# A layer step on one core: order of the splits around the first u panel and the MLP's first unit, the opening in smaller pieces, the last addition in PSUM

## The chip, the cores and the metric

One core of one Trainium2 chip. The core has a matrix engine (TensorE, PE; its weight loads are listed as PEld), a vector engine (VectorE, DVE), a scalar engine (ScalarE, ACT), a general engine (GpSimd, POOL), a sync engine that issues transfers (SyncE, SP) and sixteen DMA engines. The metric is device time in microseconds (us) of one execution; less is better.

## The reference

One layer of a hybrid decoder, for a prompt of 512 tokens and for 8 sequences with 4 new tokens each (32 sample rows), width 1024, fp32:

```python
h = _rmsnorm(x, g_mix)
z = h @ w_in                     # u 512 | va 512 | q, k, v 1536 each | gate_a, gate_b 1024 each
u = jax.nn.gelu(u)
va = _rmsnorm(jax.nn.gelu(va), g_v)
a = mix_a(u, va, w_s, b_s)       # causal mixing inside chunks of 128
...                              # q, k normed and rotated
b, kv_states = mix_b(q, k, v)    # three groups of windowed attention; the sample rows read cached keys and values
merged = jax.nn.sigmoid(gate_a) * (a @ w_oa) + jax.nn.sigmoid(gate_b) * (b @ w_ob)
x = x + merged @ w_o
h2 = _rmsnorm(x, g_ffn)
x = x + jnp.square(jax.nn.relu(h2 @ w_ff1)) @ w_ff2
gate = jax.nn.sigmoid(_rmsnorm(x, g_ple) @ w_ple_gate)
x = x + gate * (pe @ w_ple_proj)
```

Outputs are x of the prompt and of the sample rows, the new caches of keys and values, and rows of va.

## The kernel before

The kernel is written engine by engine, each engine's instructions in the order in which they stand, with semaphores between them. No scheduler moves anything.

**Products.** Every fp32 operand is split in a high and a low part: `w_hi` is a rounded copy that ACT makes of the landed weights `w_raw` (lines 750 and 760), `w_lo` is `w_raw - w_hi`, made by DVE (lines 1700 and 1713). Likewise `h_hi` and `h_lo` of the normed activations. A product is three passes, high by high, high by low and low by high (lines 1315 to 1317 and 1341).

**Panels, units, banks.** The weights are loaded in panels of 1 MB, each in two halves of 512 KB (`load_panel` on SP, line 629). A panel gives two or three units; a unit is one accumulation in PSUM that ACT then empties (`evacuate(u)`) or DVE does. Slots of the first stage run through `UNITS`: units 0 to 53 are q, k and v (tokens on partitions), 54 to 59 va, 60 to 63 u (features on partitions, 544 columns for 512 + 32 tokens), then the gates and the output products. Unit u from 60 on uses one of two pairs of PSUM banks, `gm[0:2]` or `gm[2:4]`, by the parity of u, so unit 62 can start when unit 60's pair is empty, and when the split of its panel, number 21, is done. In between the products of a unit PE does the pieces of attention (`between`): scores (line 1502), transposes (line 1440), values (line 1519).

**What an engine does in a slot.** In slot s ACT either splits the next panel ahead of `evacuate(s)` or behind it. `late_split(s)` says behind, for units with `sub == 0` of the kinds in `NATURAL` ("k", "q", "v", "va") or "oa". DVE asks the same function. Slot 60 is the first of panel 20, so there panel 21 is split, ahead of the emptying of unit 60 (`sq` on line 846, `z` on line 847). SP issues in slot order: in slot 59 two broadcasts of 256 KB each, `gv_b` and `bs_b` (lines 705 and 706), then, in slot 60's turn, the two halves of panel 21.

**The opening.** SP loads x tiles 0 and 1 (`xn`, 128 rows of 1024), the first panel, then the rest; ACT's queue loads `g_row` and `ident`. ACT squares tiles 0 and 1 (line 1040), POOL makes the factor, DVE scales the tile (line 1999), PE transposes it into four-block halves (line 1401), ACT copies `h_hi` (line 1047) and DVE subtracts `h_lo` (line 2006). Until then PE runs products on a constant tile (`busy`, line 1561) around the spreading of `g_row` over all rows (line 1568). Unit 3 is the first of panel 1, whose split stands in slot 0, behind `evacuate(0)` and sixteen row squares of unit 0 (line 816).

**The MLP's start.** The MLP has four groups of eight panels, from panel `P_FF`. Later panels of a group use sums of activations and of weights to save a product ("seven products"): ACT multiplies `xT` by its gain (`gain_x`, line 1183, eight blocks `x_gain`), DVE adds pairs (`combine`, line 1771, `xc_sum`), ACT copies `xc_hi` (`combined_hi`, line 1191) and DVE subtracts `xc_lo` (`combined_lo`, line 1778). In the first panel all eight gains and the first two sums' casts stand ahead of `hidden_unit(0)`, which empties the first unit (`z`, line 1169).

**The end.** The last stage has eight blocks m of 128 features. For each, a gate is computed, `x += 0.5 * (tanh + 1) * proj`, then PE transposes the block back to rows (`y_transposes`, lines 1553 and 1556, into `psT[n % 2]` and `psSO`), ACT copies it to `xn` and `xs` (lines 1156 and 1157), and SP stores (lines 720 and 723). Block 7 goes in two halves of 272 columns: DVE lines 2287, 2289 and 2291, ACT's tanh between. Its transposes of two blocks wait for a half each, then one copy of 512 columns (line 1157) and one store of 256 KB from ACT's queue (line 1160).

## Time and profile before

| | |
|---|---|
| median of three runs | 1032.64 us (1032.61 to 1039.87) |
| profiled execution | 1035.18 us |
| its span, first to last instruction | 1033.4 us |
| mean granted clock of PE over the span | 0.997 of full |
| busy: DVE, ACT, POOL | 773.2 us (75%), 518.3 us (50%), 240.7 us (23%) |
| DMA | 195.89 MB, 190 GB/s |

The profile lists every instruction of one execution with its start, duration, line and what ended the idle time ahead of it on its engine. A repeated instruction stands in one row with its count. Durations of neighbouring PE records overlap, since matmuls are pipelined, so how fast PE moves is read from the starts. PEclk is the share of PE's full clock that was granted in a stretch. Lines are those of the kernel before.

### The profile page before, as it was taken

To read this page: it belongs to the slowest core of one execution; us is meant where nothing else is said; L and a number is where in the kernel's file an instruction comes from. 1 tells how busy PE (TensorE), PEld (TensorE's weight loads), DVE (VectorE), ACT (ScalarE), POOL (GpSimd) and SP (SyncE) were. 2 spreads that over 40 slices of the span, in tenths; PEclk is the share of its full clock that TensorE was granted. 3 is DMA by queue.
4 is the path that set the end of the run, shared out by engine and by line. 5 is a ranking of instruction groups with operands and counts; after the bars stand their busy time and mean duration, and the time that the engine had idled before them with its cause. 6 is when DMAs were issued, how large, how long until landed. Compare 5 with 4: busy or idle time off the path is not lost.

```text
span 1033.4 us, 20851 instructions
## 1 busy us (share of the span) xinstructions
PE 1019.3 (99%) x8301; PEld 1005.4 (97%) x8302; DVE 773.2 (75%) x1002; ACT 518.3 (50%) x1253; POOL 240.7 (23%) x381
## 2 busy tenths in 40 slices
PE   9999999999999989999999999999999999999997
PEld 8999999999999989999999989999999999999997
DVE  6679888988999688999673378657846875786553
ACT  6772788559835574352364486314512531453332
POOL 1441233122322003958201210001000100103300
PEclk9999999999999999999999999999999999999999
DMA  6557555777687755776833346645754674573512
GB/s 187 202 184 234 197 178 202 234 235 211 231 246 211 212 200 166 224 217 177 287 126 122 123 143 226 210 153 173 263 196 141 212 246 152 173 254 131 167 49 87
DMA packets 131636, 195.89 MB, mean 190 GB/s; under 512 B 32322, under 2 KB 109474, under 8 KB 129748
## 3 DMA queue, kind: packets, MB, share of 16 engines
q1 hardware_dynamic: 107616, 125.51, 38.3%
q0 software_dynamic: 10560, 63.28, 18.2%
q10 hardware_dynamic: 13364, 5.77, 2.0%
q8 instruction: 66, 1.08, 0.4%
q14 instruction: 30, 0.25, 0.1%
HBM read 185.55 MB, written 62.00 MB: 240 GB/s over the span
## 4 chain that ended last, share of the span: by engine, by line
PE 72%; DVE 11%; ACT 5%; DMA 4%; issue 4%; POOL 3%; SPq 2%; ACTq 0%; DVEq 0%
PE gm L1341 28%; PE gm L1595 7%; PE gm L1315 4%; PE gm L1316 4%; PE gm L1317 4%; PE psSO L1595 4%; PE psT L1595 3%; PE psSO L1643 2%; PE psSO L1341 2%; PE psT L1341 2%; PE psT L1643 2%; POOL kv L2352 2%; DVE kv L1940 2%; DVE acc L1946 2%; DVE w_lo L1700 1%
## 5 line engine op out<-in xcount | busy, mean ns | idle before, releaser
L1315 PE MATMUL gm<-w_hi,h_hi 128*128 128x256 f32 x640 | 186.9, 292 | 1.1 <-ACT z L840 0.5
L1316 PE MATMUL gm<-w_hi,h_lo 128*128 128x256 f32 x640 | 180.6, 282 | 0.0
L1317 PE MATMUL gm<-w_lo,h_hi 128*128 128x256 f32 x640 | 179.9, 281 | 0.0
L1341 PE MATMUL gm<-h_hi,w_hi 128*128 128x272 f32 x624 | 132.6, 294 | 4.1 <-ACT z L847 2.8
L1341 PE MATMUL gm<-h_hi,w_lo 128*128 128x272 f32 x624 | 129.6, 289 | 0.0
L1341 PE MATMUL gm<-h_lo,w_hi 128*128 128x272 f32 x624 | 129.2, 289 | 0.0
L1315 PEld LDWEIGHTS gm<-w_hi,h_hi 128*128 128x128 f32 x640 | 120.6, 188 | 3.5 <-issue 1.0
L1317 PEld LDWEIGHTS gm<-w_lo,h_hi 128*128 128x128 f32 x640 | 121.0, 189 | 0.0
L1316 PEld LDWEIGHTS gm<-w_hi,h_lo 128*128 128x128 f32 x640 | 120.5, 188 | 0.0
L2341 POOL DMA_DIRECT2D out_kvs<-in_cache_kv_w x64 | 35.0, 546 | 345.3 <-PE gm L1341 122.8
L1700 DVE TENSOR_TENSOR w_lo<-w_raw,w_hi 128x1024 fp32r<-128x1024 f32 x76 | 90.6, 1228 | 25.4 <-ACT w_hi L750 24.8
L1341 PEld LDWEIGHTS gm<-h_hi,w_hi 128*128 128x128 f32 x624 | 98.0, 189 | 5.3 <-ACT z L847 3.0
L1341 PEld LDWEIGHTS gm<-h_lo,w_hi 128*128 128x128 f32 x624 | 98.5, 189 | 0.0
L1341 PEld LDWEIGHTS gm<-h_hi,w_lo 128*128 128x128 f32 x624 | 98.0, 190 | 0.0
L750 ACT CAST w_hi<-w_raw 128x1024 fp32r<-128x1024 f32 x76 | 77.1, 1048 | 34.9 <-DMA w_raw<-in_w_in 22.0
L760 ACT CAST w_hi<-w_raw 128x1024 fp32r<-128x1024 f32 x49 | 50.2, 1047 | 84.1 <-PE psSO L1341 28.5
L1341 PE MATMUL gm<-x_hi,w_hi 128*128 128x272 f32 x384 | 80.4, 291 | 0.1
L1341 PE MATMUL gm<-x_hi,w_lo 128*128 128x272 f32 x384 | 79.5, 288 | 0.0
L1341 PE MATMUL gm<-x_lo,w_hi 128*128 128x272 f32 x384 | 79.2, 288 | 0.0
L2352 POOL DMA_DIRECT2D kv<-in_cache_kv_w x128 | 69.4, 705 | 33.3 <-DVE acc L1946 16.9
L1713 DVE TENSOR_TENSOR w_lo<-w_raw,w_hi 128x1024 fp32r<-128x1024 f32 x49 | 59.0, 1221 | 12.0 <-ACT w_hi L760 11.7
L816 ACT ACTIVATE sq<-z 128x64 f32<-128x64 f32 (+1 forms) x240 | 58.6, 245 | 4.1 <-DVE z L1844 2.8
(372 smaller groups left out, 2649.0 us busy)
## 6 DMA issues: line engine op xcount, KB each, us to landing
out_kvs<-in_cache_kv_w POOLq DMA_DIRECT2D x64, 510.0 KB, 4.7
w_raw<-in_w_in SPq DMA_DIRECT2D x60, 512.0 KB, 6.1
w_raw<-in_w_ff SPq DMA_DIRECT2D x36, 512.0 KB, 5.4
kv<-in_cache_kv_w SPq DMA_DIRECT2D x128, 128.0 KB
kv<-in_cache_kv_w SPq DMA_DIRECT2D x64, 256.0 KB
out_kvs<-in_cache_kv_w POOLq DMA_DIRECT2D x32, 508.0 KB, 5.3
w_more<-in_w_ff SPq DMA_DIRECT2D x26, 512.0 KB, 5.7
kv<-in_cache_kv_w POOLq DMA_DIRECT2D x128, 64.0 KB, 3.3
```

The lines of the kernel that those rows point to most:

```text
L750: nc.scalar.copy(w_hi[:, r, hh * 1024:(hh + 1) * 1024], w_raw[:, hh]).then_inc(w_hi_done, 1)
L760: nc.scalar.copy(w_pair(w_hi, PAIRS[p] + n).rearrange("p (k n) -> p k n", k=4), raw(p, hh)).then_inc(w_hi_done, 1)
L816: last = nc.scalar.activation(sq[rows, r, HD * x:HD * x + HD], src[:, HD * x:HD * x + HD], ACT.Square, scale=HD ** -0.5, accum_out=st[at, ...
L1315: nc.tensor.matmul(out, lh, wh, start=k == 0, stop=False)
L1316: nc.tensor.matmul(out, ll, wh, start=False, stop=False)
L1317: last = nc.tensor.matmul(out, lh, wl, start=False, stop=k == KD - 1)
L1341: last = nc.tensor.matmul(pair[:, half, 0:HALF], w, x[:, k0 + k, half * HALF:(half + 1) * HALF], start=first, stop=end)
L1595: last = nc.tensor.matmul(bank[:, 0:HALF], w[wx][:, k], x[xx][:, k], start=start and k == 0 and wx == xx, stop=k == 3 and wx == 1, skip_gr ...
L1643: last = nc.tensor.matmul(banks(u + sub)[:, half, 0:HALF], w, x[:, k, half * HALF:(half + 1) * HALF], start=first, stop=end, skip_group_ch ...
L1700: vec.tensor_tensor(w_lo[:, r, cols], w_raw[:, hh], w_hi[:, r, cols].bitcast(F32), ALU.subtract).then_inc(w_lo_done, 1)
L1713: vec.tensor_tensor(w_pair(w_lo, x).rearrange("p (k n) -> p k n", k=4), raw(p, hh), w_pair(w_hi, x).rearrange("p (k n) -> p k n", k=4).bit ...
L2352: pool.dma_start(dst, src).then_inc(late_landed[n % RING], 16)
```

## The change

**Opening.** `ident` is loaded from SP's queue, behind x tiles 0 and 1 and ahead of panel 0. Tiles 0 and 1 are scaled in two halves of 512 columns each, and their transposes wait for the half. The first panel is split in four quarters instead of two halves, interleaved with the half tiles of `h_hi` and `h_lo`. The warm-up products are 3 + 2 instead of 4 + 5. The split of panel 1 stands behind x tiles 2 and 3, ahead of the sample rows' transposes and of slot 0.

**u panel.** `late_split` is true for slot 60 too, so panel 21 is split behind the emptying of unit 60. The two broadcasts are issued in slot 60, behind panel 21, and have a semaphore of their own, `gates_in`, which only slot 63's scaling of `va` waits for.

**MLP.** In the first panel two of the gains stand between the casts of the two weight halves; `combined_hi(0)`, `combined_hi(1)`, `combined_lo(0)` and `combined_lo(1)` stand behind `hidden_unit(0)`.

**End.** For block 7 DVE computes `xT + 0.5 * proj` beforehand (`y_based`), and per half only `z = 0.5 * tanh * proj`. PE adds the two in PSUM while it turns them to rows, with a fp32 product by `ident` each (ten products instead of the last five transposes), in two different banks for the halves. The last copy goes in two halves of 256 columns, each with its own store of 128 KB, the first from SP, the second from ACT.

```diff
-    return sub == 0 and (kind in NATURAL or kind == "oa")
+    return sub == 0 and (kind in NATURAL or kind == "oa" or s == UNIT["u", 0])
...
+            sp.dma_start(ident[:], t["c_ident"]).then_inc(ident_in, 16)
             load_panel(0)
...
-                if s == 59:
-                    sp.dma_start(gv_b[:], t["g_v"].partition_broadcast(128)).then_inc(const2_in, 16)
-                    sp.dma_start(bs_b[:], t["b_s"].partition_broadcast(128)).then_inc(const2_in, 16)
+                if s == 60:
+                    sp.dma_start(gv_b[:], t["g_v"].partition_broadcast(128)).then_inc(gates_in, 16)
+                    sp.dma_start(bs_b[:], t["b_s"].partition_broadcast(128)).then_inc(gates_in, 16)
...
+                if m1 == KD:
+                    sp.wait_ge(y_first, 1)
+                    sp.dma_start(t["y_prompt"].rearrange("(b p) d -> p b d", p=128)[:, 0:2, cols], xn[:, 0:2, cols]).then_inc(y_stored, 16)
...
-            act.dma_start(ident[:], t["c_ident"]).then_inc(ident_in, 16)
             square_tile(0)
             square_tile(1)
             first_hi(0)
-            tile_hi(0)
+            tile_half_hi(0, 0)
             first_hi(1)
+            tile_half_hi(0, 1)
+            first_hi(2)
+            first_hi(3)
             tile_hi(1)
...
             tile_hi(3)
+            split_hi(1, 1, None)
...
+            def take_last():
+
+                m = KD - 1
+                n, cols = TINDEX[("y", m)], slice(128 * m, 128 * m + 128)
+                act.wait_ge(y_half, 1)
+                nc.scalar.copy(xn[:, 0:2, cols], psT[:, n % 2, 0:256].rearrange("p (a n) -> p a n", a=2)).then_inc(y_first, 1)
+                act.wait_ge(t_ready, n + 1)
+                nc.scalar.copy(xn[:, 2:4, cols], psT[:, (n + 1) % 2, 256:512].rearrange("p (a n) -> p a n", a=2)).then_inc(t_out, 1)
...
+                if p == P_FF:
+                    gain_x(0)
+                    gain_x(1)
                 if p != SEVENS[0] and (after or not new):
                     raw_hi(p + 1, 1)
...
                 if p == P_FF:
-                    for k in range(KD):
+                    for k in range(2, KD):
                         gain_x(k)
-                    combined_hi(0)
-                    combined_hi(1)
                 for sub in range(2):
+                    if p == P_FF and sub:
+                        combined_hi(0)
+                        combined_hi(1)
...
+            def last_sums():
+
+                m = KD - 1
+                n, r = TINDEX[("y", m)], (zc(U_PG + m) - 1) % 2
+                pe.wait_ge(t_out, n)
+                pe.wait_ge(y_based, 1)
+                pe.wait_ge(y_nat, m)
+                for half in range(2):
+                    blocks = [(psT[:, (n + half) % 2, 128 * a:128 * a + 128], slice(128 * a, 128 * a + 128)) for a in (2 * half, 2 * half + 1)]
+                    if half:
+                        blocks.insert(0, (psO[0:NS, 0:128], slice(SEQ, NT)))
+                    early = blocks[:-1]
+                    for out, cols in early:
+                        nc.tensor.matmul(out, xT[:, m, cols], ident[:], start=True, stop=False)
+                    pe.wait_ge(half_x, half + 1)
+                    for out, cols in early:
+                        nc.tensor.matmul(out, z[:, r, cols], ident[:], start=False, stop=True)
...
-            busy(4)
+            busy(3)
...
-            busy(5)
+            busy(2)
...
-                link(vec.scalar_tensor_tensor(out=z[:, r, cols], in0=z[:, r, cols], scalar=1.0, in1=proj[:, m, cols], op0=ALU.add,
-                                              op1=ALU.mult))
-                vec.scalar_tensor_tensor(out=xT[:, m, cols], in0=z[:, r, cols], scalar=0.5, in1=xT[:, m, cols], op0=ALU.mult,
-                                         op1=ALU.add).then_inc(half_x, 1)
+                vec.scalar_tensor_tensor(out=z[:, r, cols], in0=z[:, r, cols], scalar=0.5, in1=proj[:, m, cols], op0=ALU.mult,
+                                         op1=ALU.mult).then_inc(half_x, 1)
```

On ACT, from the end of unit 59 (`sq` from `z`) to the first attention copy `PT` behind unit 60, in the kernel before:

```order
L912 ACTIVATE sq<-z 32x256
L903 ACTIVATE sq<-sq 32x256
L750 CAST w_hi<-w_raw 128x1024 x2
L846 ACTIVATE sq<-gm 128x544
L847 COPY z<-gm 128x544
L966 COPY PT<-psT 128x512
```

and after the change:

```order
L918 ACTIVATE sq<-z 32x256
L909 ACTIVATE sq<-sq 32x256
L852 ACTIVATE sq<-gm 128x544
L853 COPY z<-gm 128x544
L756 CAST w_hi<-w_raw 128x1024 x2
L972 COPY PT<-psT 128x512
```

The two casts of panel 21 have moved from ahead of the emptying of unit 60 (`sq`, `z`) to behind it.

On ACT at the start of the MLP, from the last panel's casts of `w_hi` to the emptying of the first unit (`z`, then `x_hi`, `sqf`; the numbers in names are buffers), before:

```order
L760 CAST w_hi<-w_raw 128x1024 x2
L1183 ACTIVATE x_gain_123<-xT,gcol 128x544 x4
L1183 ACTIVATE x_gain_124<-xT,gcol 128x544 x4
L1191 ACTIVATE xc_hi_115<-xc_sum_121 128x1088
L1191 ACTIVATE xc_hi_113<-xc_sum_122 128x1088
L1169 ACTIVATE z<-gm 128x544
L1171 ACTIVATE x_hi<-z 128x544
L1176 ACTIVATE sqf<-z 128x544
```

and after:

```order
L766 CAST w_hi<-w_raw 128x1024
L1203 ACTIVATE x_gain_123<-xT,gcol 128x544 x2
L766 CAST w_hi<-w_raw 128x1024
L1203 ACTIVATE x_gain_123<-xT,gcol 128x544 x2
L1203 ACTIVATE x_gain_124<-xT,gcol 128x544 x4
L1189 ACTIVATE z<-gm 128x544
L1191 ACTIVATE x_hi<-z 128x544
L1196 ACTIVATE sqf<-z 128x544
L1211 ACTIVATE xc_hi_115<-xc_sum_121 128x1088
L1211 ACTIVATE xc_hi_113<-xc_sum_122 128x1088
L1189 ACTIVATE z<-gm 128x544
```

Two gains stand between the two casts of `w_hi`, and the casts of `xc_hi` stand behind the emptying of the first unit.

On PE at the very end, from the last gate product on, before (the first five transposes are of block 6):

```order
L1354 MATMUL gm<-h_hi,w_lo 128x272
L1553 MATMUL psT<-ident,xT 128x128 x4
L1556 MATMUL psSO<-ident,xT 32x128
L1553 MATMUL psT<-ident,xT 128x128 x4
L1556 MATMUL psSO<-ident,xT 32x128
```

and after:

```order
L1584 MATMUL psT<-ident,xT 128x128 x4
L1587 MATMUL psSO<-ident,xT 32x128
L1602 MATMUL psT<-ident,xT 128x128
L1605 MATMUL psT<-ident,z 128x128
L1607 MATMUL psT<-ident,xT 128x128
L1608 MATMUL psT<-ident,z 128x128
L1602 MATMUL psSO<-ident,xT 32x128
L1602 MATMUL psT<-ident,xT 128x128
L1605 MATMUL psSO<-ident,z 32x128
L1605 MATMUL psT<-ident,z 128x128
L1607 MATMUL psT<-ident,xT 128x128
L1608 MATMUL psT<-ident,z 128x128
```

The five transposes of block 7 are replaced by ten products, of `xT` and `z` with `ident`, and the wait for a half stands inside them.

## Rows read from the trace of the kernel before

**Rows 1.** Page, part 1: engine, busy us (share), instructions.

```profile
PE 1019.3 (99%) x8301; PEld 1005.4 (97%) x8302; DVE 773.2 (75%) x1002; ACT 518.3 (50%) x1253; POOL 240.7 (23%) x381
```

**Rows 2.** Waits of PE: engine line waited for: us, times, longest.

```profile
PE gm L1341 <- ACT z L847: 2.8, 1, 2.8
PE gm L1561 <- POOL V L2326: 1.6, 1, 1.6
PE gm L1341 <- ACT z L1169: 1.2, 1, 1.2
PE psT L1553 <- DVE xT L2291: 1.2, 1, 1.2
...
PE gm L1315 <- ACT z L840: 0.5, 1, 0.5
```

**Rows 3.** Windows table: us, busy of PE, PEld, DVE, ACT, POOL, PEclk, DMA, GB/s.

```profile
364.60:368.10 3.50, 3.24 (x13) 2.93 (x14) 3.47 (x5) 2.45 (x8) 0.00 (x0) 0.52 0.88 258
```

**Rows 4.** Timeline of PE, opening: start, us, line, out<-in xcount [idle <-releaser].

```profile
6.17 2.50 PE L1561 MATMUL gm<-ones 128*128 128x128 f32 x10
8.46 1.66 PE L1401 MATMUL psT<-ident,xn 128*128 128x128 f32 x8
...
10.93 0.38 PE L1315 MATMUL gm<-w_hi,h_hi 128*128 128x256 f32 x1
...
13.10 0.35 PE L1315 MATMUL gm<-w_hi,h_hi 128*128 128x256 f32 x1 [0.48 <-DVE w_lo L1706]
...
16.39 1.04 PE L1401 MATMUL psSO<-ident,xn 128*128 128x128 f32 x8
```

**Rows 5.** Timeline of DVE, opening.

```profile
6.45 2.51 DVE L1999 SCALAR_TENSOR_TENSOR xn<-xn,st,gm 128x1024 f32<-128x1024 f32 x2 [6.45 <-POOL st L2321]
```

**Rows 6.** Timeline of ACT, opening.

```profile
12.54 1.08 ACT L1040 ACTIVATE junk<-xn 128x1024 f32<-128x1024 f32 x1
```

**Rows 7.** Timeline of PE, units 61 and 62.

```profile
353.03 0.41 PE L1341 MATMUL gm<-h_hi,w_hi 128*128 128x272 f32 x2
...
354.61 1.16 PE L1502 MATMUL psSO<-kT,qT 64*128 64x128 f32 x8
...
364.60 0.75 PE L1341 MATMUL gm<-h_hi,w_hi 128*128 128x272 f32 x2 [2.79 <-ACT z L847]
...
367.87 1.26 PE L1502 MATMUL psSO<-kT,qT 64*128 64x128 f32 x8 [0.25 <-ACT psSO L1125]
```

**Rows 8.** Timeline of ACT, ahead of unit 62.

```profile
360.95 1.05 ACT L750 CAST w_hi<-w_raw 128x1024 fp32r<-128x1024 f32 x1 [4.72 <-DMA w_raw<-in_w_in]
```

**Rows 9.** Timeline of SP's DMA queue, the second broadcast.

```profile
348.23 2.25 SPq L706 DMA_DIRECT2D bs_b<-in_b_s  x1
```

**Rows 10.** Timeline of DVE, ahead of unit 62.

```profile
362.03 1.23 DVE L1700 TENSOR_TENSOR w_lo<-w_raw,w_hi 128x1024 fp32r<-128x1024 f32 x1 [5.35 <-ACT w_hi L750]
```

**Rows 11.** Windows table, columns as in rows 3.

```profile
399.00:495.00 96.00, 95.81 (x767) 95.26 (x766) 92.49 (x97) 37.60 (x55) 69.42 (x130) 1.00 0.68 197
```

**Rows 12.** Timeline of ACT, start of the MLP.

```profile
608.37 1.05 ACT L760 CAST w_hi<-w_raw 128x1024 fp32r<-128x1024 f32 x1 [1.91 <-DMA w_raw<-in_w_ff]
609.33 5.22 ACT L1183 ACTIVATE x_gain<-xT,gcol 128x544 f32<-128x544 f32 x8
...
618.13 0.61 ACT L1169 ACTIVATE z<-gm 128x544 f32<-128x544 f32 x1
```

**Rows 13.** Timeline of PE, a product of line 1464 (fp32, four calls).

```profile
397.99 1.05 PE L1464 MATMUL psT<-wsT,va 128*128 128x128 f32 x8
```

**Rows 14.** Timeline of ACT, end.

```profile
1027.73 0.57 ACT L1157 COPY xn<-psT 128x512 f32<-128x512 f32 x1
1029.27 0.58 ACT L1157 COPY xn<-psT 128x512 f32<-128x512 f32 x1 [0.97 <-PE psSO L1556]
```

**Rows 15.** DMA issues: op xcount, KB each, median us to landing.

```profile
out_y_prompt<-xn ACTq DMA_DIRECT2D x1, 256.0 KB, 3.0
...
out_y_sample<-xs SPq DMA_DIRECT2D x1, 64.0 KB, 1.6
```

More of the change, by code:

```diff
@@ L1087, in _ @@
                 evacuate(s)
-                if late_split(s):
+                if late_split(s) and s:
                     split_hi(p + 1, (p + 1) % 2, panel_end(p - 1) if p >= 1 else None)
@@ L1292, in panel_split @@
             def panel_split(p, n, k):
-                if k * n % 1024 == 0:
+                if p == 0 and k % 4 == 0:
+                    pe.wait_ge(first_hi_done, k // 4 + 1)
+                    pe.wait_ge(first_lo_done, k // 4 + 1)
+                elif p == 0 and k % 2 == 0:
+                    pe.wait_ge(w_hi_done, k // 4 + 1)
+                    pe.wait_ge(w_lo_done, k // 4 + 1)
+                elif k * n % 1024 == 0:
                     pe.wait_ge(w_hi_done, 2 * p + k * n // 1024 + 1)
@@ L1398, in x_transposes @@
                     for half in range(2):
+                        if a < 2:
+                            pe.wait_ge(x_scaled if half else x_half, a + 1)
                         for k in range(4):
@@ L1556, in y_transposes @@
                 nc.tensor.transpose(psO[0:NS, 0:128], xT[:, m, SEQ:NT], ident[:]).then_inc(t_ready, 1)
+            def last_sums():
[14 more added lines that the diff above has]
+                        nc.tensor.matmul(out, z[:, r, cols], ident[:], start=False, stop=True)
+                    out, cols = blocks[-1]
+                    nc.tensor.matmul(out, xT[:, m, cols], ident[:], start=True, stop=False)
+                    last = nc.tensor.matmul(out, z[:, r, cols], ident[:], start=False, stop=True)
+                    last.then_inc(t_ready if half else y_half, 1)
             def busy(n):
@@ L1998, in scale_tile @@
                 dve.wait_ge(x_rstd, a + 1)
-                vec.scalar_tensor_tensor(out=v, in0=v, scalar=st[0:rows, 0, a:a + 1], in1=gm[0:rows, 2:4].rearrange("p a n -> p (a n)"),
-                                         op0=ALU.mult, op1=ALU.mult).then_inc(x_scaled, 1)
+                if a < 2:
+                    for half, done in ((0, x_half), (1, x_scaled)):
+                        h = v[:, 512 * half:512 * half + 512]
+                        vec.scalar_tensor_tensor(out=h, in0=h, scalar=st[0:rows, 0, a:a + 1], in1=gm[0:rows, 2 + half],
+                                                 op0=ALU.mult, op1=ALU.mult).then_inc(done, 1)
+                else:
+                    vec.scalar_tensor_tensor(out=v, in0=v, scalar=st[0:rows, 0, a:a + 1], in1=gm[0:rows, 2:4].rearrange("p a n -> p (a n)"),
+                                             op0=ALU.mult, op1=ALU.mult).then_inc(x_scaled, 1)
             def tile_half_lo(a, half):
@@ L2179, in _ @@
                     (take_keys if CHUNKS[n][0] == "keys" else take_values)(n)
-                if late_split(s):
+                if late_split(s) and s:
                     split_lo(p + 1, (p + 1) % 2)
```

64 lines of the change are left out of this document (38 added, 26 removed).

## Prediction

> **What bounds the kernel now.** I read the page first: TensorE (PE) is busy 1019.3 of 1033.4 us [rows 1]. An engine that is busy 99% of the span can be relieved of work or of stalls, and the change takes no matrix product of the layer away, so the next view is the list of what PE waited for. It is short [rows 2]: 2.8 us for a copy `z` on ScalarE (ACT) of line 847, 1.6 for GpSimd's first ones, 1.2 for the first MLP unit's copy (line 1169), 1.2 for the last sum (line 2291), 0.5 for a copy of line 840. Each occurs once, so each has one place in the timeline. Last I read the granted clock around the longest of them: 0.52 of full over the 3.50 us behind the 2.8 us wait [rows 3], so for that stretch PE ran at the lower of its two levels, 1.2 instead of 2.4 GHz. A stall there costs its own length and slow matmuls behind it. The change has four parts, one at each of these places, and the sum goes part by part.
>
> **Opening.** The first eight transposes start at 8.46 and take 1.66 us at the low clock (a set at full clock takes 1.04 at 16.39), the first product starts at 10.93, and PE waits 0.48 us at 13.10 for the second half of `w_lo` [rows 4]. Two things precede 8.46: ten records of warm-up work from 6.17, some 0.23 each, and VectorE's (DVE) scaling of x tile 0, the first half of 2.51 us from 6.45 [rows 4, 5], so until 7.70. After the change four records of warm-up are left there (6.17 + 4 x 0.23 = 7.1) and the first half of tile 0 is scaled after some 0.65 us, at 7.1. Transposes start at about 7.2. They will not all keep that lead of 1.2 us, for DVE has a queue behind them: scaling ends at 8.96 as before, then come four weight quarters and two half tiles of `h_lo`, six pieces of about 0.65 (half of a piece like the 1.25 of [rows 5]), the last at 12.9. The last quarter of panel 0 is then needed by products that stand after 13.10 + 6 x 0.12 = 13.8 in the program of before, and are possible at 12.9: 0.9 earlier. The x tile 2 keeps pace: its squares began at 12.54 behind the four casts of tiles and weights [rows 6], which the earlier transposes move by as much, so its transposes come at about 15.5 instead of 16.39. I take **0.9**; at least 0.4 (the later pieces arrive no earlier than now, only the 0.48 wait goes), at most 1.2. The move of ident's load from ACT's queue to SP's puts it behind two x tiles and ahead of the weights; its landing bounds the same 7.2 and I leave it within these bounds. Unit 3's wait of 0.5 [rows 2] comes from a split of panel 1 that stands on ACT behind a copy and sixteen squares, and has the copy that unit 3 also needs behind it; put ahead of them, it delays neither. That is **0.5**, from 0 to 0.65. Opening: 1.4, from 0.4 to 1.85.
>
> **The u panel.** In unit 61 the six pairs of products ahead of the scores take from 353.03 to 354.61, 1.58 us; in unit 62 they come after an idle 2.79, take from 364.60 to 367.87, 3.27, and the scores behind them are 0.10 longer (1.26 instead of 1.16) [rows 7]. The stop and its slow wake are 2.79 + 3.27 - 1.58 + 0.10 = **4.6 us**. Why it stops: ACT sits idle 4.72 us until the weights of panel 21 land, casts them (360.95), and only behind both casts empties unit 60's bank, on which unit 62 waits [rows 8]. Exchanged, the bank is emptied at about 356, in that idle time. But unit 62 also needs the split itself, so the weights must come earlier too. They are queued behind two broadcasts on SP, of which the second alone holds the queue's issue for 2.25 us [rows 9]; issued ahead of both (0.45 + 2.25), the weights land at least 2.7 us earlier: cast 358.25 to 359.3, `w_lo` (1.23, [rows 10]) until 360.6, before PE wants it at 361.65. The broadcasts' own bytes, 512 KB, no longer share the way, which is more margin. I take the whole 4.6. From below: if the weights land when they do now, DVE's first half is done at 362.03 + 1.23 = 363.26 and PE resumes at 363.35 instead of 364.60: 1.25. The broadcasts' own readers hold nothing up: the first is slot 63's scaling of `va`, behind unit 62 in any case.
>
> What can take from it later: between 399 and 495 DVE is busy 92.49 of 96 us [rows 11], so there it has 3.5 us of slack and PE, shifted forward, runs into it. PE comes forward by 1.4 + 4.6 = 6.0, DVE by the idle 5.35 us that stood before its `w_lo` [rows 10]. The 0.65 between them is lost in whole if every unit of that stretch leans on DVE, not at all if none does; I take half, **0.3**.
>
> **MLP's first unit.** The bank of unit 0 is emptied by line 1169 at 618.13, behind eight gains (5.22 us from 609.33) and two casts of `xc_hi` that wait for DVE's sums [rows 12]. PE waits 1.2 us [rows 2]. With two gains moved into the 1.91 us in which ACT idles ahead of the second weight half [rows 12] and the casts put behind the unit, the copy starts when six gains are done: 609.33 + 6 x 0.65 = 613.3. That is 4.8 us earlier than 618.13, so the wait goes whole: **1.2**, at least 0.8 if the casts, now later, hold up a later panel, at most 1.5.
>
> **The tail.** Now: DVE writes z, then x; five transposes; ACT copies 0.58 us at 1029.27 [rows 14] and issues the last store, 256 KB, which takes 3.0 us to land [rows 15]. After: one DVE operation fewer per half, but ten additions on PE in place of the last transposes. A fp32 product of 128 x 128 leaves two records per call and eight records start within 1.05 - 0.27 = 0.78 us, 0.112 each [rows 13]; ten calls are 20 x 0.112 = 2.24. They start only when block 6's copy has freed the second bank, at about 1028.35 (that copy runs 0.57 us from 1027.73 [rows 14]), and end at 1030.6, where the transposes now end before 1029.27. The last copy is 256 columns instead of 512, about 0.4 between half of 0.58 and the whole: it ends at 1031.0 against 1029.85, 1.15 later. Its store is 128 KB: between 1.6 us at 64 KB and 3.0 at 256 KB [rows 15], about 2.1, 0.9 less. Sum: **0.3 longer**, from 0.5 shorter (PE passes overlap with the wait and the store is as short as 64 KB) to 1.2 longer (the store as long as now).
>
> The row of line 1464 shows two records for a fp32 product [rows 13], and 2.24 us rests on it. By the Trainium skill, "FP8 and Floating Point Precision", section on TensorE's precision notes, true fp32 takes four passes through the array; by that ten additions would be 4.5 us and the tail 2.5 longer. No row here shows four, so the row decides.
>
> **Sum.** -1.4 - 4.6 + 0.3 - 1.2 + 0.3 = **-6.6**. The profiled execution took 1035.18 us for its span of 1033.4; the median of the three runs, 1032.64, is 2.5 lower, and the terms are stalls that any execution has, so I take them off the median: 1026.0 (and 1028.6 for a profiled one).
>
> **Rivals.** (1) *DVE gives the u panel's gain back*. DVE's loads of cached keys and values come by their own queue; if those and not the split set DVE's pace after 366, DVE stays where it is and PE meets it before 495: of the 6.0 us, what exceeds 3.5 of slack [rows 11] is lost, 2.5 instead of 0.3. Against it: DVE's 5.35 idle us end with the split, not with a load. 1032.64 - 4.4 = 1028.2. (2) *The weights of panel 21 land no earlier*, since other loads share the way: 1.25 instead of 4.6, and the 0.3 is not lost. 1032.64 - 3.55 = 1029.1. For it: nothing shows which packets filled the way; against: 2.7 us of issue are gone from ahead of them. (3) *The tail is dearer than a store saves*, 1.2 instead of 0.3: 1026.9. (4) *The clock rises later in the opening*. PE does eight records fewer of warm-up, and the first transposes are at the low level [rows 4]. At that level the same products take about twice the time (3.27 instead of 1.58, [rows 3, 7]), so each us by which the full clock comes later costs 0.5. A delay of 3 us: 1.5, hence 1027.5. This is also the way to the other side: from a delay of 13.2 us on (13.2 x 0.5 = 6.6) the kernel is slower than before, and 20 us would give 1036.0. Against it stands that from 7.2 on PE has as much to do as now.
>
> **Chances.** Forecast 0.54 (its own range 1024.8 to 1027.1), rival 1 0.14, rival 2 0.09, rival 3 0.08, rival 4 0.10, of which 0.02 lie above 1032.64; 0.05 for more than the sum (every part at its upper end: 1.85 + 4.6 + 1.5 + 0.5 = 8.45, so 1024.2, less if DVE's stretch gains too). A range of 1023.6 to 1029.6 holds all but the slow end of rival 4, a tenth of rivals 1 and 2 each, and unknown more on both sides: about 0.85. About 1%, 10.3 us, is what a measurement of this kernel can tell from no change. Only a gain beyond all upper bounds would pass it on one side (0.03), only a clock that stays low for some 34 us on the other (0.02): within 1% 0.95.
>
> **What would show it.** Opening: first transpose at 7.2, first product some 0.5 earlier, unit 3 without a wait. The u panel: `z` of line 853 ahead of the casts on ACT, weights landing before 358.3, no PE wait of over 0.3 us there and a granted clock of 1.00 throughout 361 to 368. MLP: no wait on line 1189. Tail: ten additions in 2.2 us, the last store issued at about 1.2 us later relative to block 6's transposes. I am wrong if new PE waits on DVE of over 1 us stand between 399 and 495, if the opening's full clock comes past 12, or if the tail's additions show four records each.

## The result and the profile after

| | before | after |
|---|---|---|
| median, executions measured together | 1036.69 us of 15 (1032.23 to 1040.69) | 1030.22 us of 15 (1027.27 to 1033.68) |
| ratio after to before, 95% interval | | 0.9943 [0.9926, 0.9959] |
| second measurement, after / before | 1035.57 of 16 | 1029.31 of 8, 0.9935 [0.9914, 0.9955] |
| profiled execution, its span | 1035.18, 1033.4 | 1032.49, 1030.7 |
| TensorE busy | 1019.3 us (99%) | 1019.2 us (99%) |

The change makes the kernel 0.57% faster, 4.2 to 7.7 us of 1036.7; the forecast was 6.6 us. The time itself, 1030.22, lies above the forecast range of 1023.6 to 1029.6. So the difference came out near the forecast and the time did not. Part of that nearness is luck: the terms as measured below add up to 4.45 us, and the rest is not explained.

What PE waits for after the change (engine, line waited for, us in all, times, longest), where [rows 2] stood before:

```profile
...
PE gm L1371 <- DVE w_lo L1753: 1.6, 1, 1.6
PE psSO L1535 <- ACT psSO L1139: 1.4, 1, 1.4
PE psT L1602 <- ACT xn L1170: 1.1, 1, 1.1
PE gm L1621 <- DMA g_row<-in_g_mix: 1.0, 1, 1.0
PE psT L1473 <- ACT prob L1132: 0.9, 1, 0.9
...
```

The wait on a copy `z` of 2.8 us is gone, and so are those of lines 1169 and 840. In place of the first stand 1.6 us for `w_lo` and 1.4 for `psSO`, and 0.9 us for `prob`, which was not there; the shorter warm-up waits 1.0 us for `g_row` instead of 0.5. At the end the additions wait 1.1 us for block 6's copy (line 1170), about as long as the last transposes waited for the last sum.

The opening, PE, the same columns as [rows 4]:

```profile
7.25 1.94 PE L1434 MATMUL psT<-ident,xn 128*128 128x128 f32 x8
...
10.55 0.56 PE L1345 MATMUL gm<-w_hi,h_hi 128*128 128x256 f32 x1
10.91 0.41 PE L1346 MATMUL gm<-w_hi,h_lo 128*128 128x256 f32 x1
11.13 0.41 PE L1347 MATMUL gm<-w_lo,h_hi 128*128 128x256 f32 x1
11.34 0.41 PE L1345 MATMUL gm<-w_hi,h_hi 128*128 128x256 f32 x1
```

The transposes start at 7.25 instead of 8.46, as forecast, and the first product at 10.55 instead of 10.93. But the products start 0.21 us apart until 12.2 (here at 10.91, 11.13 and 11.34), where in the kernel before they started 0.12 apart from 11.15 on: the lower level lasts longer in this execution.

Around unit 62, ACT, SP's queue and PE, where [rows 8], [rows 9] and [rows 7] stood:

```profile
356.31 0.60 ACT L852 ACTIVATE sq<-gm 128x544 f32<-128x544 f32 x1
356.81 0.59 ACT L853 COPY z<-gm 128x544 f32<-128x544 f32 x1
361.10 1.05 ACT L756 CAST w_hi<-w_raw 128x1024 fp32r<-128x1024 f32 x1 [3.71 <-DMA w_raw<-in_w_in]
363.41 1.05 ACT L756 CAST w_hi<-w_raw 128x1024 fp32r<-128x1024 f32 x1 [1.26 <-DMA w_raw<-in_w_in]
...
366.01 0.59 ACT L1139 CAST psSO<-masks 128x512 f32<-128x512 bf16 x1
```

```profile
341.96 5.96 SPq L643 DMA_DIRECT2D kv<-in_cache_kv_w  x6
347.97 2.42 SPq L631 DMA_DIRECT2D w_raw<-in_w_in  x2
350.43 3.50 SPq L708 DMA_DIRECT2D gv_b<-in_g_v  x1
```

```profile
363.55 0.49 PE L1371 MATMUL gm<-h_hi,w_hi 128*128 128x272 f32 x2 [1.58 <-DVE w_lo L1753]
...
366.65 1.16 PE L1535 MATMUL psSO<-kT,qT 64*128 64x128 f32 x8 [1.36 <-ACT psSO L1139]
```

ACT empties unit 60 at 356.31 to 357.40, in what was idle time. The weights of panel 21 are issued at 347.97, 2.5 us earlier than before (350.51), and land when they did: the casts start at 361.10 and 363.41, against 360.95 and 362.48. So PE waits for the split instead of the emptying, 1.58 us, and then 1.36 for the scores' mask `psSO`, which ACT writes only behind its second cast. The granted clock stays at 1.00 all the same, where [rows 3] show 0.52 before (columns as there):

```profile
363.55:368.00 4.45, 3.08 (x22) 2.75 (x23) 3.47 (x3) 4.42 (x11) 0.00 (x0) 1.00 0.88 243
```

The MLP's first unit and the end (ACT, then PE, then ACT's store):

```profile
606.95 3.95 ACT L1203 ACTIVATE x_gain<-xT,gcol 128x544 f32<-128x544 f32 x6
610.80 0.61 ACT L1189 ACTIVATE z<-gm 128x544 f32<-128x544 f32 x1
```

```profile
1024.80 0.49 PE L1602 MATMUL psT<-ident,xT 128*128 128x128 f32 x2 [1.07 <-ACT xn L1170]
1025.12 0.39 PE L1605 MATMUL psT<-ident,z 128*128 128x128 f32 x2
1025.35 0.39 PE L1607 MATMUL psT<-ident,xT 128*128 128x128 f32 x2
1025.57 0.39 PE L1608 MATMUL psT<-ident,z 128*128 128x128 f32 x2
1025.88 0.41 PE L1602 MATMUL psSO<-ident,xT 128*32 128x128 f32 x2
1026.22 0.49 PE L1602 MATMUL psT<-ident,xT 128*128 128x128 f32 x2
1026.64 0.41 PE L1605 MATMUL psSO<-ident,z 128*32 128x128 f32 x2
1026.97 0.49 PE L1605 MATMUL psT<-ident,z 128*128 128x128 f32 x2
1027.30 0.39 PE L1607 MATMUL psT<-ident,xT 128*128 128x128 f32 x2
1027.52 0.39 PE L1608 MATMUL psT<-ident,z 128*128 128x128 f32 x2
```

```profile
1028.35 0.39 ACTq L1181 DMA_DIRECT2D out_y_prompt<-xn  x1
```

The first MLP unit is emptied at 610.80, 7.3 us earlier than [rows 12] show, of which 1.7 are the lead that the kernel had by then (the table below). At the end the ten additions run from 1024.80 to about 1027.9, 3.1 us, and the last store is issued at 1028.35.

To follow the lead through the kernel I took the start of the same PE instruction in each trace and the time between two such starts. The marks are the products that start at 28.39 (unit 3), 361.40 (the last pair ahead of unit 62), 399, 473, 610, 622, 660 and 1026 us in the kernel before. Times in us; the last column ends with the span. The experiments of the next section are in it.

| kernel | to 28.39 | to 361.40 | to 399 | to 473 | to 610 | to 622 | to 660 | to 1026 | to the end |
|---|---|---|---|---|---|---|---|---|---|
| before | 28.39 | 333.00 | 37.62 | 73.96 | 136.99 | 11.99 | 37.99 | 366.00 | 7.41 |
| after | 27.41 | 334.16 | 36.12 | 73.97 | 136.65 | 10.53 | 37.56 | 365.99 | 8.28 |
| after, second trace | 27.72 | 332.27 | 32.88 | 74.13 | 137.44 | 10.53 | 37.56 | 366.00 | 8.28 |
| opening alone | 28.33 | 333.22 | 34.78 | 74.13 | 138.57 | 10.95 | 38.00 | 366.00 | 7.40 |
| u panel alone | 28.73 | 332.58 | 32.88 | 74.35 | 137.63 | 11.82 | 37.98 | 366.00 | 7.39 |
| MLP alone | 29.64 | 333.12 | 35.82 | 74.26 | 140.00 | 10.53 | 37.56 | 366.01 | 7.39 |
| end alone | 28.92 | 333.96 | 37.50 | 73.96 | 138.01 | 12.06 | 37.98 | 366.00 | 8.30 |
| split order only | 28.69 | 332.06 | 33.64 | 73.97 | 137.20 | 11.79 | 37.99 | 365.98 | 7.39 |
| broadcasts only | 29.13 | 332.81 | 34.83 | 73.97 | 138.98 | 11.89 | 38.01 | 365.99 | 7.39 |
| old warm-up | 27.88 | 332.32 | 32.88 | 73.96 | 136.84 | 10.53 | 37.56 | 366.00 | 8.29 |
| two stores | 27.28 | 333.08 | 34.08 | 73.96 | 138.79 | 10.53 | 37.56 | 366.00 | 7.46 |
| early panel | 27.21 | 331.70 | 32.88 | 74.14 | 139.70 | 10.53 | 37.56 | 366.01 | 7.39 |
| ob order | 27.15 | 332.59 | 33.26 | 74.03 | 137.32 | 10.53 | 37.56 | 365.99 | 8.30 |
| all together | 28.17 | 332.75 | 32.88 | 73.97 | 136.77 | 10.53 | 37.56 | 365.98 | 6.14 |

Some columns are the same to 0.1 us wherever the code is the same (to 660, to 1026, the end), and the one to 473 to 0.4. Others differ between traces of the same code in that stretch: to 399 it takes 34.8 to 37.6 with the order of before, to 610 136.7 to 140.0 whatever the kernel, to 361.40 331.7 to 334.2, the opening varies by 1.2 and the stretch to 622, with the MLP of before, by 1.1. The executions of the kernel before spread over 8.5 us; these stretches are where the traces let such a spread arise.

### The profile page after: what moved, and what is told of

It reads as the page before. It is cut to its first block, busy times and chain, and to the rows that moved or that the text cites. A ratio compares the mean times of both kernels' runs of the same rounds, so it can differ in the third digit from the quotient of the medians.

```text
span 1030.7 us, 20873 instructions
## 1 busy us (share of the span) xinstructions
PE 1019.2 (99%) x8308; PEld 1005.8 (98%) x8309; DVE 772.3 (75%) x1005; ACT 518.4 (50%) x1256; POOL 241.1 (23%) x381
## 4 chain that ended last, share of the span: by engine, by line
PE 79%; DVE 9%; SPq 4%; DMA 3%; ACT 3%; issue 2%; POOL 0%; ACTq 0%; DVEq 0%
PE gm L1371 36%; PE gm L1648 7%; PE psSO L1648 4%; PE gm L1345 4%; PE gm L1346 4%; PE gm L1347 4%; PE psT L1648 3%; DMA w_raw<-in_w_in 3%; PE psSO L1696 2%; PE psSO L1371 2%; PE psT L1371 2%; PE psT L1696 2%; SPq L643 2%; DVE acc L1999 2%; DVE kv L1993 2%
## 5 line engine op out<-in xcount | busy, mean ns | idle before, releaser
L1371 PEld LDWEIGHTS gm<-x_lo,w_hi 128*128 128x128 f32 x384 | 60.3, 188 | 0.0
```

Of the source, the lines that this page charges most:

```text
L1371: last = nc.tensor.matmul(pair[:, half, 0:HALF], w, x[:, k0 + k, half * HALF:(half + 1) * HALF], start=first, stop=end)
```

## The experiments

**The four parts, each alone.** Theory 1 is the prediction's: stalls add up. Theory 2 came from the trace of after: the stretch around unit 62 is set by landings.

Opening alone, the edit in words:

```diff
+ ident from SP behind x tiles 0 and 1; busy(3), busy(2); halves of x tiles 0 and 1
+ first_hi(0..3), first_lo(0..3); split_hi(1, 1, None), split_lo(1, 1) behind x tile 3
```

> Only the opening's part of the change. Theory 1 (stalls add up, as the prediction summed them): unit 3 starts about 1.0 us earlier, as in the changed kernel (27.41 against 28.39), and the end comes 1.0 us earlier. Theory 2 (the stretch from 335 to 366 us is set by the landing of SP's transfers, at times that do not depend on PE): the lead of 1.0 us at unit 3 is gone by unit 62, because panel 21 lands when it did, the wait there grows from 2.8 to about 3.8 us, and the end comes 0 to 0.3 us earlier. On the clock both expect what the changed kernel showed: records 0.21 us apart until about 12.2 us instead of 9.7.

Measured: ratio 0.9973 [0.9952, 0.9994], so 0.6 to 5.0 us faster. Its trace starts unit 3 at 28.33, only 0.06 ahead of the trace of before, since its first product waited 0.92 us for `h_lo` until 11.46. One trace against one says nothing at this size. Over the seven traces with the new opening unit 3 starts at 27.15 to 28.33, mean 27.61; over the six with the old one at 28.39 to 29.64, mean 28.92: **1.3 us**. Theory 2's claim that the lead is lost by unit 62 is not borne out: the stretch to 361.40 has a mean of 332.9 in the six with the old opening and 332.8 in the eight with the new one, and the stretch to 399 is not longer here (34.78) than in the other traces with the old order on ACT (34.83 to 37.62). The 0.9 us that the first trace of after lost on `prob` ahead of 361.40 was that execution's; the next longest such wait there is 0.2.

The u panel alone:

```diff
-    return sub == 0 and (kind in NATURAL or kind == "oa")
+    return sub == 0 and (kind in NATURAL or kind == "oa" or s == UNIT["u", 0])
...
-                if s == 59:   # gv_b, bs_b into const2_in
+                if s == 60:   # gv_b, bs_b into gates_in, behind panel 21
```

> Only the u panel's part (bank emptied ahead of the split, both broadcasts behind panel 21). Theory 1: weights land at least 2.7 us earlier, no wait of over 0.3 us at unit 62, 4.6 us faster. Theory 2: the weights land within 1 us of 360.9 and 362.5 as before, since what they wait for is the bytes queued ahead of them and not the broadcasts; PE waits about 1.6 us for w_lo at unit 62 and about 1 us for the mask of the scores; no slow clock behind the shorter wait; 1.0 to 2.5 us faster.

Measured: ratio 0.9969 [0.9950, 0.9987], 1.3 to 5.2 us faster. In its trace the weights landed by 357.39 and PE did not wait at unit 62; the stretch to 399 took 32.88. The interval holds the times of both theories, and the trace looks like theory 1 where that of after looks like theory 2. So the landing itself differs between executions, and the pieces had to be taken apart.

The MLP alone:

```diff
+                if p == P_FF:
+                    gain_x(0)
+                    gain_x(1)
...                        # combined_hi(0), (1), combined_lo(0), (1) behind hidden_unit(0)
```

> Only the MLP's part. Both theories: the wait of 1.2 us on the first unit's emptying goes and nothing takes its place, 1.2 to 1.8 us faster (0.4 of it at a later wait near 635 us). If late casts of xc_hi hurt, a new wait near 620 to 640 us shows and the gain is under 0.8.

Measured: ratio 0.9980 [0.9960, 1.0001]. By the table the stretch to 622 falls to 10.53 in all eight traces with this part, from 10.95 to 12.06 (mean 11.75), and the next from 38.0 to 37.56: **1.65 us**, as expected, and no new wait stands behind it.

The end alone:

```diff
-            y_transposes(KD - 1)
+            last_sums()
...                        # take_last, y_first, two stores of 128 KB
```

> Only the end's part. The prediction's term: 0.3 us slower (ten additions in 2.24 us, store of half the size 0.9 shorter). Rival, as the trace of the changed kernel reads (from the last gate product to the end of the span 7.5 instead of 6.6 us, the additions 3.1 us): 0.8 to 0.9 us slower. If the first store saves more than that, the time is within 0.2 us of before.

Measured: ratio 1.0004 [0.9986, 1.0023]; the stretch to the end 8.30 us against 7.39 to 7.41: **0.9 us slower**, as in all five traces with the additions. The rival's size holds.

**Where does the u panel's time go?** The two pieces apart (in words), the whole change once more, and the load ahead of what SP had queued:

```diff
  split order only: late_split as in the change; gv_b, bs_b stay in slot 59
  broadcasts only:  gv_b, bs_b as in the change; late_split as before
  early panel (with the changed opening and MLP, the end of before):
-                if sub == 0 and p + 1 < len(PANELS) and s != 54:
+                if sub == 0 and p + 1 < len(PANELS) and s not in (54, UNIT["u", 0]):
                     load_panel(p + 1)
+                if s == 58:
+                    load_panel(UNITS[UNIT["u", 0]][0] + 1)
```

> Of the u panel's part only the order on ACT (bank emptied ahead of the split), the two broadcasts stay ahead of panel 21 on SP. If the broadcasts' place matters (the prediction's step), panel 21's first half lands some 18.4 us behind the first of the six loads of cached values as in before (17.9 to 18.9 there), and with both parts at least 2.7 earlier; if not, there is no difference to the two runs with both parts (17.1 and 19.1).

> Of the u panel's part only the move of the two broadcasts behind panel 21; ACT goes on splitting ahead of the emptying. By the prediction's step panel 21's first half lands some 15 us behind the first of the six loads of cached values instead of 18.4; by theory 2 at 17 to 19, and unit 62 waits as before, the stretch from unit 61 to the scores of unit 62 taking 3.5 to 7.1 us.

> The changed kernel once more, for a second trace of the same program. If executions differ by where transfers land, the stretches from 330 to 370 and from 495 to 560 us differ from the first trace by 1 us or more while all others agree within 0.1; then a sum made from one trace has an error of some us in these terms whatever its mechanism.

> The changed kernel without its new end (that of before in its place), and panel 21's load issued ahead of six loads of cached values of 256 KB each instead of behind them. Theory 2 (the landing of panel 21 is set by the bytes queued ahead of it on SP, the cached values and not the broadcasts): the weights land 5 us or more ahead of the time at which unit 62 wants them, no wait of PE at unit 62, the stretch from the last product of unit 61 to the scores of unit 62 falls from 3.8 to 7.1 (before) to about 2.0 us, 2 to 4 us less than the changed kernel's 5.6. Rival: the bytes of the cached values are shared among queues whatever the order, then the weights land within 1 us of before, relative to the first of the six loads 17 to 19 us. What could be lost: the cached values come later and DVE waits for them between 366 and 400, PE behind it.

Measured, from the first of the six loads of cached values (SP) to the first cast (ACT), with the broadcasts ahead of panel 21: 18.9, 18.3, 18.3, 17.9 and, split order only, 18.8, mean 18.4. With the broadcasts behind: 19.1 (after), 17.1, 18.0, 17.3, 17.5, 16.8 and, broadcasts only, 17.8, mean 17.7. The move of the broadcasts is worth 0.8 us of landing where the prediction wanted at least 2.7, less than the 2.3 by which landings of one order differ among themselves. Between the two traces of after the stretch to 361.40 differs by 1.9 us, to 399 by 3.2 and to 610 by 0.8, the opening by 0.3 and all others by at most 0.2: about what was expected of executions that differ by landings. The second trace of after, ACT and SP:

```profile
356.20 1.05 ACT L756 CAST w_hi<-w_raw 128x1024 fp32r<-128x1024 f32 x1 [1.66 <-DMA w_raw<-in_w_in]
```

```profile
338.86 5.36 SPq L643 DMA_DIRECT2D kv<-in_cache_kv_w  x6
344.27 1.00 SPq L631 DMA_DIRECT2D w_raw<-in_w_in  x2
```

Here the six loads began at 338.86, 3.1 us earlier than in the first trace of after, the weights landed by 356.20 and no wait was left. With the weights ahead of the six loads (early panel: SP; what the trace says of the two weight loads from issue to landing, least, median and most; then the same for the first trace of after, where they stand behind the six):

```profile
339.19 2.52 SPq L631 DMA_DIRECT2D w_raw<-in_w_in  x2
341.74 3.84 SPq L643 DMA_DIRECT2D kv<-in_cache_kv_w  x6
```

```profile
DMA to landing us min/median/max: 5.2/5.4/5.6
```

```profile
DMA to landing us min/median/max: 13.1/14.0/14.9
```

5.2 to 5.6 us instead of 13.1 to 14.9. ACT's casts follow the emptying without a wait:

```profile
353.64 0.60 ACT L851 ACTIVATE sq<-gm 128x544 f32<-128x544 f32 x1
354.15 0.59 ACT L852 COPY z<-gm 128x544 f32<-128x544 f32 x1
354.64 1.99 ACT L755 CAST w_hi<-w_raw 128x1024 fp32r<-128x1024 f32 x2
```

So the landing is set by what SP has queued ahead, and the cached values, 1.5 MB, are what matters; PE does not wait for them later (to 399 and 473 as elsewhere). On PE, with the old order on ACT the stretch to 399 takes 34.8 to 37.6 (five traces, mean 36.1), with the new one 32.9 to 36.1 (seven traces without the early load, mean 33.7), and 32.88, its length without any wait, with the early load. The difference of the means is **2.4 us**. The order alone gives it in its one trace (33.64, the mean of both parts together); the broadcasts alone, 34.83, stay in the range of the old order. So the order on ACT is enough, and what the broadcasts add is not shown.

Part of it is the clock. In three of the five traces with the old order it fell to half for some 3 us behind PE's waits: before (0.52 on average from 364.6 to 368.1), MLP alone (0.57 from 367.0 to 371.0) and end alone (0.66 from 368.0 to 373.0). It fell in none of the nine with the new order. The length of one wait does not sort them: PE had stood 1.5 us in opening alone and in broadcasts only without a fall, and 1.3 us in MLP alone with one. The executions without a trace agree: over the span, the mean granted clock is 0.998 in 59 of the kernel before (0.995 to 1.000) and 1.000 in 23 of the changed one (0.999 to 1.000).

The run of early panel as a whole, 0.9936 [0.9912, 0.9959], is not faster than the changed kernel beyond its interval; in the traced execution the stretch to 610 took 139.70, which takes back what the u panel had saved.

**What is that stretch?** In the early panel's trace PE waits there 1.72 us, at 514.57. PE, and ACT ahead of it:

```profile
514.57 0.52 PE L1364 MATMUL gm<-x_hi,w_hi 128*128 128x272 f32 x2 [1.72 <-ACT z L895]
```

```profile
511.66 1.05 ACT L755 CAST w_hi<-w_raw 128x1024 fp32r<-128x1024 f32 x1 [5.56 <-DMA w_raw<-in_w_ob]
512.96 1.04 ACT L755 CAST w_hi<-w_raw 128x1024 fp32r<-128x1024 f32 x1 [0.25 <-DMA w_raw<-in_w_ob]
513.91 0.60 ACT L895 COPY z<-gm 128x544 f32<-128x544 f32 x1
```

The copy `z` (line 895) that empties the first unit of `w_ob` stands behind both casts of the next panel, which wait for a load that SP issued behind the reload of x, 2 MB. It is the u panel's pattern once more. One line puts the emptying ahead there, in the changed kernel:

```diff
-    return sub == 0 and (kind in NATURAL or kind == "oa" or s == UNIT["u", 0])
+    return sub == 0 and (kind in NATURAL or kind in ("oa", "ob") or s == UNIT["u", 0])
```

> The changed kernel as it is, with one line more: the first unit of each w_ob panel is emptied ahead of the next panel's split. If the stretch from 473 to 610 us varies (136.7 to 140.0 in nine traces) because that split waits for weights that land 11 to 15 us behind the reload of x (2 MB), it takes 136.5 to 137.2 in this trace and the wait on that unit's emptying is not in the list; if not, it lies anywhere between 136.7 and 140.

Measured: 137.32, no wait on that emptying in the list, 0.1 us over what was expected; ratio 0.9933 [0.9915, 0.9951]. Twelve traces without the line have a mean of 138.1 there. The length alone would not show it, since four of the twelve are at 137.2 or below. The wait does: in nine of the twelve PE waits 0.3 to 1.7 us for that emptying, in three not at all (mean of the twelve 0.8). Where the next panel's halves landed 10.9 to 11.9 us from issue (MLP alone, broadcasts only, two stores, early panel) it waited 1.7. Here they landed 11.1 and 11.0 us from issue, as late as there, and PE did not wait; the run with everything together (10.8 and 10.5) is a second such trace.

**The opening's warm-up.** 

```diff
-            busy(3)
+            busy(4)
...
-            busy(2)
+            busy(5)
```

> The changed kernel with the warm-up of before (4 and 5 products instead of 3 and 2). If the shorter warm-up gives the opening its gain, the first transposes start at 8.4 to 8.8 as before and unit 3 at 28.0 or later, against 27.2 to 28.3 (mean 27.7) in the changed opening and 28.4 to 29.6 (mean 28.9) before. If the quarters and halves give it, unit 3 starts at 27.5 or earlier. On the clock: products at the lower level until 9.7 to 12.4 in both openings; if the shorter warm-up delays it, at most 10.5 here.

Measured: first transposes at 8.44, as before, yet unit 3 at 27.88. That meets neither of the two bounds set for it; it lies inside the range of the new opening (27.15 to 28.33) and ahead of all six traces with the old one. The clock: starts are 0.21 us apart until about 10.8 here, until 9.7 to 12.4 in the six traces with the old opening (mean 10.6) and until 9.2 to 12.4 in the seven with the new one (mean 10.9). So in this one trace most of the opening's gain is there without the shorter warm-up and without earlier transposes, which leaves the quarters, the halves, the place of `ident` and the earlier split of panel 1; these were not taken apart. That the shorter warm-up delays the clock is not shown and not excluded: executions differ more.

**Another end.** DVE and the transposes as before, but two banks, two copies and two stores:

```diff
-                    nc.tensor.transpose(psT[:, n % 2, 128 * a:128 * a + 128], xT[:, m, 128 * a:128 * a + 128], ident[:])
+                    bank = (n + 1) % 2 if m == KD - 1 and a >= 2 else n % 2
+                    last = nc.tensor.transpose(psT[:, bank, 128 * a:128 * a + 128], xT[:, m, 128 * a:128 * a + 128], ident[:])
+                    if m == KD - 1 and a == 1:
+                        last.then_inc(y_half, 1)
...                        # last_sums and y_based are gone, DVE as before; the copies and stores stay as in the change
```

> The changed kernel with another end: DVE and the transposes of the last block are those of before, but its two halves go into two PSUM banks, are copied separately (256 columns each) and stored separately (128 KB each, the first from SP). Theory: ten fp32 additions are what the end of the changed kernel pays for, and the smaller last store is what it gains. Then from the last gate product to the end of the span it takes 7.4 us less 0.2 (copy) less 1.0 to 1.2 (store), so 6.0 to 6.2, against 7.4 before and 8.3 with the additions, and the whole is about 2 us faster than the changed kernel, about 7 us faster than before. Rival: the last store's landing is bound by something else than its size, then 7.0 to 7.3.

Measured: the end takes 7.46, above the ranges of the theory and of its rival, so the theory fell; ratio 0.9929 [0.9901, 0.9957]. The stores from issue to landing (KB, us) say why:

```profile
out_y_prompt<-xn SPq DMA_DIRECT2D x1, 768.0 KB, 3.6
...
out_y_prompt<-xn ACTq DMA_DIRECT2D x1, 128.0 KB, 3.2
```

The last 128 KB take 3.2 us, where the changed kernel's took 1.8: they are issued at 1025.07, while the 768 KB store of the three blocks before, issued at 1023.66, is under way until 1027.3. In the kernel before it is the same: 768 KB issued at 1028.32 land at 1031.94, the last 256 KB at 1032.87. In the changed kernel the 768 KB store, issued at 1024.77, had landed (1028.36) when the last store was issued at 1028.35. So with the additions PE sets the end, and without them the 768 KB store does. The additions' 3.1 us run while that store needs its 3.6, and the two ends differ by 0.9 only.

**All together.** Early panel, `w_ob` order, and this end with the 768 KB sent as 512 and 256:

```diff
-            for m0, m1 in ((0, 4), (4, 7), (7, 8)):
+            for m0, m1 in ((0, 4), (4, 6), (6, 7), (7, 8)):
...                        # the other edits as above
```

> A version meant to beat both: the changed kernel's opening, u panel and MLP, with panel 21 loaded ahead of the six loads of cached values, with the first unit of each w_ob panel emptied ahead of the next panel's split (as for the u panel), and with the end of before, but its last block stored in two halves and the 768 KB store split in 512 KB (two blocks earlier) and 256 KB. Theory: the end is bound by bytes of the last stores (in the run with two halves alone the last 128 KB landed 1.0 us behind the 768 KB ahead of it, as the 256 KB did before, and it took 7.46 instead of 7.39), so with 512 KB out earlier it takes 6.1 to 6.5 us. The stretch from unit 61 to 62 stays at 2.4, the wait of 0.3 to 1.7 us for the emptying of the first w_ob unit goes, so 473 to 610 falls to 136.5 to 137.5 from 136.7 to 140.0. In sum 1025 to 1026.5, spread of the runs under 3 us, against 8 for before. Rival: what waits on landings there goes on waiting for the products' own weights, then 473 to 610 stays at 138 or more.

Measured: 1025.63 us median of four (1025.56 to 1026.59) against 1035.82 of seven, ratio **0.9903 [0.9888, 0.9918]**, faster than the kernel before. The changed kernel was not measured beside it; all four lie below the lowest of its 23 executions, 1027.27. The end takes 6.14, the stretch to 610 136.77, the one to 399 32.88. The stores and the emptying of the first `w_ob` unit ahead of the casts:

```profile
out_y_prompt<-xn SPq DMA_DIRECT2D x1, 512.0 KB, 3.3
...
out_y_prompt<-xn SPq DMA_DIRECT2D x1, 256.0 KB, 2.3
...
out_y_prompt<-xn SPq DMA_DIRECT2D x1, 128.0 KB, 2.4
out_y_prompt<-xn ACTq DMA_DIRECT2D x1, 128.0 KB, 1.9
```

```profile
510.36 0.61 ACT L898 COPY z<-gm 128x544 f32<-128x544 f32 x1 [2.38 <-PE gm L1373]
512.50 1.05 ACT L758 CAST w_hi<-w_raw 128x1024 fp32r<-128x1024 f32 x1 [1.52 <-DMA w_raw<-in_w_ob]
```

The four executions lie within 1.0 us, where the sets of before, of 7 to 35, spread over 5 to 9. That fits a spread that came largely from these landings, now out of PE's way; four executions are few to say that it is gone.

## Why the prediction was right or wrong

**The base, wrong, and the cause of the missed range.** The step "the median of the three runs, 1032.64, is 2.5 lower, and the terms are stalls that any execution has, so I take them off the median". Both halves failed. Two of the three executions fell low: 15 gave 1036.69, further sets 1035.03 (35) and 1035.57 (16). That base is 4.05 us too low, and the time lies 4.2 above the forecast: from 1036.69 the same -6.6 gives 1030.1. And the stalls are not in every execution at that size. The profiled execution's 1035.18 was typical, and the sum against it, 1028.6, was written down and set aside; it lies within 1.6 us of the 1030.22 and 0.7 of the second measurement's 1029.31. For a profiled execution it failed too: the first trace of after took 1032.49, with the stretch to 399 still 3.2 us over its shortest length.

**The u panel, mechanism half right, term too large: 2.4 instead of 4.6.** Two steps failed. "Issued ahead of both, the weights land at least 2.7 us earlier": the issue came 2.5 earlier (347.97), the landing 0.8 on average, since the six loads of cached values ahead set it; this is rival 2, to which I gave 0.09. Rival 1 had those loads on "their own queue", while six of them stood on SP's, from 342.03 on, just ahead of the broadcasts and panel 21. And the price came from one trace, which had the longest stop of the five traces with that order: 4.7 us over the 32.88 without a wait, where the mean of the five is 3.2, and 0.8 is still lost on average with the new order. The sign "no PE wait of over 0.3 us" failed in the first trace of after (1.58 and 1.36), the sign of a clock of 1.00 held in all nine. That the bank's emptying sat behind the casts, and that nothing is lost when it goes first, held.

**The opening, right: 1.3 instead of 1.4**, though no pair of traces shows it. The start of the transposes (7.25 for 7.2) held; by the one trace with the old warm-up, the shorter one, on which that start rests, is not what pays most. Rival 4, a later clock, was seen in both traces of after (12.2 and 12.4 instead of 9.7), so the sign "past 12" came, but it is seen with the old opening too (12.4 in MLP alone), and unit 3 started at 27.41 in spite of it.

**The MLP, right: 1.65 instead of 1.2**; the missing 0.4 is lost near 635 us, at a wait for `w_lo`, and goes as well.

**The end, wrong in size: 0.9 slower instead of 0.3.** The step "ten calls are 20 x 0.112 = 2.24". Two records per call is right, and where calls write the same bank in a row two records take 0.22 us (1025.35 to 1025.57, 1027.30 to 1027.52). At the start, and next to a change between `psT` and `psSO`, they take 0.31 to 0.42; six of the ten do, so 3.1 in all. With that change the width of one operand changes too, from 128 to 32, so which of the two costs the time is open. The rule of the Trainium skill that I weighed against it ("FP8 and Floating Point Precision", TensorE's precision notes, four passes) gave an estimate of 4.5 us; the additions took 3.1, and whether a record holds two passes no row tells. That estimate took one record's 0.112 us for one pass, which no row shows. The store, 1.8 us for the second 128 KB, came 0.3 under the estimate. This is rival 3's side, within its bound of 1.2.

**Taken back by DVE: 0.3 forecast, nothing seen.** The stretch to 473 is 73.96 to 74.35 in all traces; rival 1 did not happen. What varies after it (to 610) goes mostly with waits for a landing.

The terms with these sizes give -1.3 - 2.4 - 1.65 + 0.9 = -4.45 us, inside the measured -4.2 to -7.7 but at its edge; the medians differ by 6.5 and 6.3. What the rest of some 2 us is stays open. A part may be the clock: (1 - clock) x span is 2.0 us in the mean of the 59 executions of before and 0.1 in the 23 of after (the end of the span, where PE idles, counts in it too), while the five traces with the old order lose 1.7 us that way around unit 62 in three of them, 1.0 in the mean. Where the others lost it no trace shows. So the 6.6 came near by luck: three terms were too favourable by 2.9 us together (u panel 2.2, end 0.6, opening 0.1), the MLP and DVE too unfavourable by 0.75, and the remainder was in no term.

## What to carry to other kernels

A stall read from one trace is one draw. Before a term is priced, ask what ends the wait: if it is a landing, the same wait has another size in the next execution, and the sum belongs on the profiled execution's own time or on many runs, not on the median of three. Where an engine both empties a bank and prepares the next weights, and the weights may land late, empty first, and look for the same pattern elsewhere (here `w_ob`); both places gained by it. In these traces a transfer landed by the bytes queued ahead of it: move it ahead of the large ones, not of the small ones, and send a large last store in pieces as its blocks come.

## What was not expected of the hardware

In the opening the profile's granted clock reads 1.00 while starts lie 0.21 us apart instead of 0.12; there the level can only be read from the starts. The lower level ended between 9.7 and 12.4 us with the same instructions ahead. Two weight loads of 512 KB took 5.2 to 5.6 us to land when issued ahead of six loads of 256 KB on SP, and 10.4 to 14.9 behind them; a store of 128 KB took 1.8 us when the 768 KB store had landed, and 3.2 while it was under way. A wait of PE of 1.5 us left the clock up in two traces, and one of 1.3 was followed by a fall in another.
